# A hybrid encoder layer with routed experts on one core: one more expert load ahead, gathers moved between units, meta tokens loaded later, the last scaling in another order with GpSimd

## The chip, the cores and the metric

One core of one Trainium2 chip runs the whole kernel. The metric is the device time of one execution in microseconds (us), lower is better. All data is float32; where the kernel wants more accuracy than one fp32r product gives, it splits a number into a high part (fp32r) and the remainder.

## What is computed

256 tokens of width 2048, with 16 learned meta tokens ahead of them. One layer:

```python
h = concatenate([meta, x])                                   # 272 x 2048
u, yg, q, k, v = split(rmsnorm(h, norm1_g) @ w_in)
mixed = [rg_lru(u, yg) , diff_attention(q, k, v)]            # 1024 + 1024 columns
h = h + mixed @ w_out
xt = rmsnorm(h, norm2_g)
g_idx = top_1(xt @ rg_w + rg_b)                              # one of 4 groups
top_2 experts of that group by xt @ re_w + re_b
for e in range(16):                                          # SwiGLU, D 2048, F 512
    y += gate[:, e] * ((silu(xt @ w_gate[e]) * (xt @ w_up[e])) @ w_down[e])
out = rmsnorm(h + y, final_norm_g)[:, 16:]
```

The sixteen experts' weights are 12 MB each (three matrices of 4 MB), 192 MB in all; the projections add 56 MB.

## The kernel before, in words

**Engines and their program orders.** The program is written engine by engine; each engine goes through its own list in order, and semaphores tie the lists together. `block.sync` (SP) issues nearly all DMAs, in one fixed order; a wait in it holds back everything behind it. `block.scalar` (ACT) issues the small parameter loads at the start and, before the change, the load of the meta tokens `metan`.

**Start.** SP loads x into `h_res` in two pieces (`x_in[0]`, `x_in[1]`), then the first weight chunk `raw[0]` in two halves, then further chunks. PE turns x (`turn_x`, 16 column blocks), and between blocks 5 and 6 it turns the meta tokens (L1637 to L1640). ACT and DVE write the turned x as `xt_hi` and `xt_lo`; ACT makes the high part of the first weight half (`hi_half`, L713), and then PE starts on the products of the projections (L1626, L1627, L1631), which fill it up to about 290 us. DVE makes the scaled meta tokens (L1010) from what PE turned.

**Output projection.** It takes 16 loads (`load_out`) through three of the ring buffers. `mix_hi` and `mix_lo` are its inputs. While it runs, SP also issues the first expert loads, into buffers that are free by then.

**Expert loads.** Each expert needs 12 loads of 1 MB: 8 for gate and up (two for every two of the 8 steps of `hidden`), 4 for down. They are numbered 0 to 191 in the order of the list `LOADS`; `load_static(n)` waits until the place of load n is free (`S.pair_used`, counted up by PE) and issues it. 14 places take turns (`SLOTS`). The loads in `ONCE` get a place of their own that is used once, and load 19 (`LATE`) the first time a fifteenth place, over constants that are no longer needed once the table of units is made (`tab_ready`, set by DVE at L1512); so SP waits for `tab_ready` ahead of load 19, and all later loads stand behind that wait.

**Units.** A unit is one expert with up to 64 tokens. `unit_hidden(k)` is 8 steps of gate and up products (L1978); with them go the sums of the unit before (`combine`, L2005), which DVE adds to `h_res` (L1409; for the first unit L1422). `unit_down(k)` turns the result (`turn`), waits for `h_ready` and runs 4 steps of down products (L1995). The tokens of four units (a quad) are gathered by matrix products with a selection matrix: 8 gathers a quad (`gather(n)`, L1940), and ACT writes each into `x_t` (L900). `x_t` lies in the place of `mix_hi`. The gathers of the next quad are spread over the four units of this one by the tuple `split` in `next_gathers`: of a unit's gathers the first two are `early` (around `turn`, while PE would wait for ACT and DVE), the others `late` (after the second down step). Gathers 8 to 15 are those of the second quad.

**End.** Units A = 14 and B = 15 are run together in `last_two`. B's down products go in halves of columns (`half_down(f, b)`), whose loads are halves too (512 KB, L579). `sums_a(m)` and `sums_b(m)` bring the results to the tokens, DVE adds them (`add`, L1409), and `last_rest(i)` (L1567) makes the low part that `sums_b` needs. ACT squares the finished rows (L970) after it has written the two high parts (L965), and takes the root; DVE inverts it (`root_out`) and writes the output halves with `whole(t, j)` (L1594). One of the four halves goes another way: DVE multiplies it by the gain ahead of time (L1578), ACT scales it (L979). SP stores each half (L583).

Of the kernel before, what the change touches and what calls it, by code (L numbers as in the profile page):

```python
# [8 lines left out]
P = 128  # L9
# [30 lines left out]
ONCE, LATE = (10, 12, 13), 19  # L40
# [101 lines left out]
def build(nc, x, meta_tokens, norm1_g, w_in, conv_w, conv_b, gate_a_w, gate_a_b, gate_x_w, gate_x_b,  # L142
# [3 lines left out]
    with ExitStack() as ctx:  # L146
# [88 lines left out]
        def small(name, shape, dt=F32):  # L235
# [22 lines left out]
                   place("w_resid0", [P, 2, PW], F32, H_AT)[0], place("w_resid1", [P, 2, PW], F32, H_AT + SLOT_BYTES)[0]]  # L258
# [115 lines left out]
        def next_gathers(k):  # L374
# [4 lines left out]
            split = (0, 0, 3, 6, GROUPS) if g == 0 else (0, 2, 4, 6, GROUPS)  # L379
# [81 lines left out]
        def _(sp_e):  # L461
# [10 lines left out]
            for i in range(2):  # L472
                cs = slice(i * KC // 2, (i + 1) * KC // 2)
                eng.dma_start(raw[0][:, cs, :], qkv_src(0, 0)[:, cs, :]).then_inc(raw_in[0] if i else x_in[2], 16)
            load_qkv(0, 1)
# [66 lines left out]
            for q in range(OUT_RING + 2, N_OUT):  # L542
                load_out(q)
                if q - OUT_RING - 2 < WREG_SLOTS:
                    load_static(q - OUT_RING - 2)
            for ns, freed in (((7, 8), N_OUT - 2), ((9, 10), N_OUT - 1), ((11, 14, 15, 16), N_OUT)):
# [7 lines left out]
            for n in range(17, X_AT):  # L554
                load_static(n)
# [29 lines left out]
            eng.wait_ge(yout_ready, 1)  # L585
            store(0, 1)
            eng.wait_ge(scaled, 1)
            store(0, 0)
            eng.wait_ge(yout_ready, 2)
            store(1, 1)  # L590
            eng.wait_ge(yout_ready, 3)
            store(1, 0)
# [83 lines left out]


        @block.scalar
        def _(eng):
            for r, src in ((ROW_G1, norm1_g[0].rearrange("(c p) -> c p", p=P)),  # L680
# [8 lines left out]
                if r == ROW_G1:  # L689
                    eng.dma_start(metan[:, :], meta_tokens).then_inc(meta_in, 16)  # L690
# [286 lines left out]
            eng.wait_ge(y_rstd, 1)  # L977
            eng.wait_ge(by_gain, 1)
            eng.activation(yout[:, 0, 0:D // 2], yout[:, 0, 0:D // 2], ACT.Copy, scale=stat[:, YRS:YRS + 1]).then_inc(scaled, 1)  # L979

        @block.vector
        def _(eng):
# [591 lines left out]
            for m in range(4):  # L1574
                if m == 1:
                    eng.wait_ge(fgain_out, 4)
                    eng.wait_ge(S.added, 4 * B + 1)
                    eng.tensor_tensor(yout[:, 0, 0:D // 2], h_res[:, 0, 0:D // 2], fgain[:, 0:D // 2], ALU.mult)\  # L1578
                       .then_inc(by_gain, 1)
# [24 lines left out]
            whole(1, 0)  # L1604

        @block.tensor
        def _(eng):
# [29 lines left out]
            eng.wait_ge(meta_in, 16)  # L1637
            for c in range(KC):
                ins = eng.transpose(ps[:, 7, c * NM:(c + 1) * NM], metan[:, c * P:(c + 1) * P], ident[0:NM, 0:NM])
# [573 lines left out]
```

## Time and profile before

| what | value |
|---|---|
| median of 3 runs | 867.6 us (867.58 to 869.16) |
| time of the profiled execution | 868.27 us |
| its span in the profile | 866.4 us |
| PE busy | 832.3 us, 96% |
| DVE busy | 420.0 us, 48% |
| ACT busy | 276.6 us, 32% |
| GpSimd (POOL) busy | 46.9 us, 5% |
| read from memory | 263.69 MB |

The profiled execution took 868.27 us by its own clock, 1.9 us more than its span; it lies 0.7 us above the median. Busy time of PE is that of its matmuls, which are pipelined, so a share near 100% alone doesn't say that PE sets the time. `PEld` is PE's load of weights. Times in the rows are us from the start of the span, MB are 1,000,000 bytes, and a load of 1024 KB is 1.049 MB.

### The profile page before, as it was taken

The numbers are of one execution on the slowest core, as the hardware profiler recorded it, in microseconds if no ns is written. First come the engines' busy times: TensorE is split into PE (matmuls) and PEld (weight loads), VectorE is DVE, ScalarE is ACT, GpSimd is POOL, SyncE is SP. The second block draws the span as 40 slices with busy tenths as digits, with TensorE's granted clock in tenths as the row PEclk, the third lists the DMA queues.
The fourth block names the chain that finished last, engine by engine and source line by source line (L and its number), as shares of the span: only waits on it lengthen the run. The fifth ranks groups of instructions, "written<-read, shape, count | busy, mean of one in ns | idle before, by whom it ended". The sixth has DMA issues, their size and how long they took to land.

```text
span 866.4 us, 12396 instructions
## 1 busy us (share of the span) xinstructions
PE 832.3 (96%) x4968; PEld 547.9 (63%) x4968; DVE 420.0 (48%) x653; ACT 276.6 (32%) x438; POOL 46.9 (5%) x77
## 2 busy tenths in 40 slices
PE   8999999999999999999999999999999999898984
PEld 7999999999999988896443444434443344233331
DVE  5876666667888855647174222322233222312307
ACT  6644444436777643454110111101110111001113
POOL 2200000001322400000000000000000000000000
PEclk9999999999999999999999999999999999999997
DMA  9755555566565479669999999999999999999993
GB/s 251 166 149 144 143 145 146 145 179 178 163 194 158 144 282 341 243 245 394 416 365 419 421 422 419 422 421 422 421 422 421 421 421 421 422 420 421 422 415 137
DMA packets 128064, 266.42 MB, mean 307 GB/s; under 512 B 9634, under 2 KB 93699, under 8 KB 103939
## 3 DMA queue, kind: packets, MB, share of 16 engines
q1 hardware_dynamic: 127810, 265.63, 82.0%
q8 instruction: 31, 0.51, 0.2%
q10 hardware_dynamic: 210, 0.18, 0.1%
q14 instruction: 13, 0.11, 0.0%
HBM read 263.69 MB, written 2.10 MB: 307 GB/s over the span
## 4 chain that ended last, share of the span: by engine, by line
PE 79%; DMA 14%; DVE 3%; ACT 1%; issue 1%; SPq 0%; DVEq 0%; ACTq 0%
PE ps L1978 20%; PE ps L1995 10%; PE ps L1631 9%; PE ps L1626 9%; PE ps L1627 9%; PE ps L1830 7%; DMA w_late<-in_exp_w_up 6%; PE ps L2005 4%; PE ps L1838 3%; DMA w_slot<-in_exp_w_down 3%; DMA w_slot<-in_exp_w_up 3%; PE ps L1940 2%; DMA h_res<-in_x 1%; PE ps L1715 1%; PE ps L1693 1%; DMA raw<-in_w_in 1%
## 5 line engine op out<-in xcount | busy, mean ns | idle before, releaser
L1978 PE MATMUL ps<-w_slot,x_t 128*64 128x512 f32 x960 | 239.7, 600 | 5.6 <-DMA w_slot<-in_exp_w_up 4.9
L1626 PE MATMUL ps<-xt_hi,w_hi 128*128 128x272 f32 (+1 forms) x640 | 162.6, 290 | 1.6 <-ACT w_hi L713 1.6
L1627 PE MATMUL ps<-xt_lo,w_hi 128*128 128x272 f32 (+1 forms) x640 | 159.4, 285 | 0.0
L1978 PEld LDWEIGHTS ps<-w_slot,x_t 128*64 128x64 f32 x960 | 75.5, 136 | 125.8 <-issue 125.1
L987 DVE TENSOR_TENSOR w_lo<-raw,w_hi 128x2048 fp32r<-128x2048 f32 x55 | 125.5, 2285 | 32.3 <-ACT w_hi L695 32.1
L1409 DVE SCALAR_TENSOR_TENSOR h_res<-ps,gates,h_res 128x1024 f32<-128x1024 f32 x60 | 76.8, 1283 | 126.2 <-PE ps L2005 126.2
L695 ACT ACTIVATE w_hi<-raw 128x2048 fp32r<-128x2048 f32 x55 | 105.3, 1915 | 99.2 <-DMA raw<-in_w_in 59.1
L1626 PEld LDWEIGHTS ps<-xt_hi,w_hi 128*128 128x128 f32 x640 | 120.4, 188 | 4.7 <-issue 2.5
L1627 PEld LDWEIGHTS ps<-xt_lo,w_hi 128*128 128x128 f32 x640 | 120.5, 188 | 0.3
L1995 PE MATMUL ps<-w_slot,h_f 128*64 128x512 f32 x424 | 97.8, 606 | 7.8 <-DVE h_f L1441 7.5
L922 ACT ACTIVATE gu_sb<-ps,tok 128x512 f32<-128x512 f32 x16 | 11.0, 688 | 237.7 <-PE ps L1978 237.7
L1631 PE MATMUL ps<-xt_hi,w_lo 128*128 128x272 f32 (+1 forms) x640 | 85.3, 285 | 0.0
L1631 PEld LDWEIGHTS ps<-xt_hi,w_lo 128*128 128x128 f32 x640 | 81.0, 188 | 0.4 <-issue 0.4
L1995 PEld LDWEIGHTS ps<-w_slot,h_f 128*64 128x64 f32 x424 | 35.1, 138 | 59.5 <-issue 47.6
L1402 DVE TENSOR_TENSOR y_lo<-ps,y_hi 128x1024 fp32r<-128x1024 f32 x15 | 18.3, 1223 | 92.7 <-ACT y_hi L916 92.7
L1830 PE MATMUL ps<-w_hi,mix_hi 128*128 128x512 f32 (+1 forms) x144 | 50.8, 368 | 0.0
L1830 PE MATMUL ps<-w_hi,mix_lo 128*128 128x512 f32 (+1 forms) x144 | 50.5, 366 | 0.0
L916 ACT ACTIVATE y_hi<-ps 128x1024 fp32r<-128x1024 f32 x15 | 15.4, 1024 | 96.0 <-PE ps L1995 96.0
L2005 PEld LDWEIGHTS ps<-y_hi,back 64*128 64x128 f32 x120 | 11.2, 183 | 49.2 <-issue 23.5
L900 ACT ACTIVATE x_t<-ps,g2pc 128x256 f32<-128x256 f32 x64 | 25.6, 478 | 25.4 <-PE ps L1940 25.0
L1838 PE MATMUL ps<-w_lo,mix_hi 128*128 128x512 f32 (+1 forms) x144 | 32.7, 369 | 0.0
L1438 DVE SCALAR_TENSOR_TENSOR gu_t<-th,ps 128x256 f32<-128x256 f32 x16 | 6.8, 422 | 52.7 <-ACT th L924 52.7
(292 smaller groups left out, 879.9 us busy)
## 6 DMA issues: line engine op xcount, KB each, us to landing
w_slot<-in_exp_w_gate SPq DMA_DIRECT2D x62, 1024.0 KB, 18.0
w_slot<-in_exp_w_up SPq DMA_DIRECT2D x58, 1024.0 KB, 17.6
w_slot<-in_exp_w_down SPq DMA_DIRECT2D x53, 1024.0 KB, 19.1
raw<-in_w_in SPq DMA_DIRECT2D x39, 1024.0 KB, 5.8
raw<-in_w_out SPq DMA_DIRECT2D x16, 1024.0 KB, 5.1
w_late<-in_exp_w_up SPq DMA_DIRECT2D x6, 1024.0 KB, 17.7
w_late<-in_exp_w_down SPq DMA_DIRECT2D x4, 1024.0 KB, 22.8
w_slot<-in_exp_w_down SPq DMA_DIRECT2D x8, 512.0 KB, 21.2
```

The source lines that it names most:

```text
L695: eng.activation(w_hi[s][:, :, :], raw[s][:, :, :], ACT.Copy).then_inc(hi_ready, 1)
L900: eng.activation(x_row(g, kc), ps[:, (1, 7)[n % 2], j * QUAD * C:(j + 1) * QUAD * C].rearrange("p (u s) -> p u s", u=QUAD), ACT.Copy, scal ...
L987: eng.tensor_tensor(w_lo[s][:, :, :], raw[s][:, :, :], w_hi[s][:, :, :].bitcast(F32), ALU.subtract)\
L1409: return eng.scalar_tensor_tensor(out=h, in0=ps[:, bank:bank + 2, :], scalar=gates[:, t, ds(e, 1)], in1=h, op0=ALU.mult, op1=ALU.add).then ...
L1626: eng.matmul(o, w_hi[s][:, k, :], act_hi[:, k, t0:], start=(k == 0), stop=False, skip_group_check=True)
L1627: eng.matmul(o, w_hi[s][:, k, :], act_lo[:, k, t0:], start=False, stop=False, skip_group_check=True)
L1631: return eng.matmul(ps[:, acc, 0:act_hi.shape[2] - t0], w_lo[s][:, k, :], act_hi[:, k, t0:], start=False, stop=(k == KC - 1), skip_group_c ...
L1830: eng.matmul(o, mix[:, c, t * P:(t + 1) * P], w[:, cols], start=(j + cc + k == 0), stop=False, skip_group_check=True)
L1838: ins = eng.matmul(o, mix_hi[:, c, t * P:(t + 1) * P], w[:, cols], start=False, stop=(j == 3 and cc == 3), skip_group_check=True)
L1978: ins = eng.matmul(ps[side * C:(side + 1) * C, bank, :], x(2 * j + c), w_slot[slots[side]][:, half, c * F:(c + 1) * F], start=(j + c == 0) ...
L1995: ins = eng.matmul(ps[side * C:(side + 1) * C, banks[b], :], h_f[:, f, :], w_slot[slot][:, b, side * F:(side + 1) * F], start=(f == 0), st ...
L2005: ins = eng.matmul(ps[:, bank + side, :], back[rows, t * P:(t + 1) * P], y[rows, i, :], start=(y is y_hi), stop=(y is y_lo))
```

## The change

Four things, in the order of the program:

- Load 0 joins `ONCE` and gets a place of its own, the upper half of `x_t`. The loads 1 to 7 now stand where 0 to 6 stood, load 0 comes after the next to last block of the output projection's chunks, and load 17 is issued with the last group ahead of the expert phase, no longer after the wait for the first pairs.
- No gather is done in unit 1; units 2 and 3 do four each (before: 3 in unit 1, 3 in unit 2, 2 in unit 3).
- The meta tokens are loaded by SP behind the two halves of the first weight chunk, no longer by ACT, and PE turns them after all of x.
- At the end POOL multiplies both lower halves by the gain and ACT scales both; DVE does neither the multiplication nor the fourth `whole`. PE's order of `half_down` and sums changes, and so does the place of `last_rest(1)` in DVE's order.

```diff
-ONCE, LATE = (10, 12, 13), 19
+ONCE, LATE = (10, 12, 13, 0), 19
...
+                   place("w_first", [P, 2, PW], F32, X_END - SLOT_BYTES)[0]]
...
-            split = (0, 0, 3, 6, GROUPS) if g == 0 else (0, 2, 4, 6, GROUPS)
+            split = (0, 0, 0, 4, GROUPS) if g == 0 else (0, 2, 4, 6, GROUPS)
...
         # SP, behind the two halves of raw[0]
+            eng.dma_start(metan[:, :], meta_tokens).then_inc(meta_in, 16)
             load_qkv(0, 1)
...
                 if q - OUT_RING - 2 < WREG_SLOTS:
-                    load_static(q - OUT_RING - 2)
-            for ns, freed in (((7, 8), N_OUT - 2), ((9, 10), N_OUT - 1), ((11, 14, 15, 16), N_OUT)):
+                    load_static(q - OUT_RING - 1)
+            for ns, freed in (((0, 8, 9), N_OUT - 2), ((11, 10), N_OUT - 1), ((14, 15, 16, 17), N_OUT)):
                 eng.wait_ge(chunk_done, OUT0 + freed)
...
-            for n in range(17, X_AT):
+            for n in range(18, X_AT):
                 load_static(n)
...
         # SP, the stores
-            eng.wait_ge(yout_ready, 1)
-            store(0, 1)
-            eng.wait_ge(scaled, 1)
-            store(0, 0)
-            eng.wait_ge(yout_ready, 2)
-            store(1, 1)
-            eng.wait_ge(yout_ready, 3)
-            store(1, 0)
+            for t in range(NT):
+                eng.wait_ge(yout_ready, t + 1)
+                store(t, 1)
+                eng.wait_ge(scaled, t + 1)
+                store(t, 0)
...
         # POOL
+            eng.wait_ge(fgain_out, 4)
+            for t in range(NT):
+                eng.wait_ge(S.added, 4 * B + t + 1)
+                eng.tensor_tensor(yout[:, t, 0:D // 2], h_res[:, t, 0:D // 2], fgain[:, 0:D // 2], ALU.mult).then_inc(by_gain, 1)
...
         # ACT
-                if r == ROW_G1:
-                    eng.dma_start(metan[:, :], meta_tokens).then_inc(meta_in, 16)
...
-            eng.wait_ge(y_rstd, 1)
-            eng.wait_ge(by_gain, 1)
-            eng.activation(yout[:, 0, 0:D // 2], yout[:, 0, 0:D // 2], ACT.Copy, scale=stat[:, YRS:YRS + 1]).then_inc(scaled, 1)
+            for t in range(NT):
+                eng.wait_ge(y_rstd, t + 1)
+                eng.wait_ge(by_gain, t + 1)
+                eng.activation(yout[:, t, 0:D // 2], yout[:, t, 0:D // 2], ACT.Copy, scale=stat[:, YRS + t:YRS + t + 1])\
+                   .then_inc(scaled, 1)
...
         # DVE
             for m in range(4):
-                if m == 1:
-                    eng.wait_ge(fgain_out, 4)
-                    eng.wait_ge(S.added, 4 * B + 1)
-                    eng.tensor_tensor(yout[:, 0, 0:D // 2], h_res[:, 0, 0:D // 2], fgain[:, 0:D // 2], ALU.mult)\
-                       .then_inc(by_gain, 1)
+                if m == 2:
                     last_rest(1)
                 add(S, B, m, B, m % 2, m // 2, SUMS[B][m])
                 if m > 0 and m < 3:
...
             whole(1, 1)
-            whole(1, 0)
...
         # PE, start: the 16 transposes of metan go from behind turn_x(X_FIRST - 1) to behind turn_x(KC - 1)
...
         # PE, end
                 half_down(0, 0)
                 half_down(1, 0)
-                sums_a(0)
-                sums_a(1)
-                sums_a(2)
                 half_down(2, 0)
+                for m in range(3):
+                    sums_a(m)
                 half_down(3, 0).then_inc(y_half, 1)
                 sums_a(3)
                 half_down(0, 1)
                 half_down(1, 1)
                 sums_b(0)
                 half_down(2, 1)
+                sums_b(1)
                 half_down(3, 1).then_inc(S.pair_used, FC)
-                for m in range(1, 4):
+                for m in range(2, 4):
                     sums_b(m)
```

## Rows read from the trace of the kernel before

**Rows 1.** The page: what the DMA engines moved in 40 slices of the span.

```profile
GB/s 251 166 149 144 143 145 146 145 179 178 163 194 158 144 282 341 243 245 394 416 365 419 421 422 419 422 421 422 421 422 421 421 421 421 422 420 421 422 415 137
```

**Rows 2.** Busy time by stretch; the last three columns: granted clock, DMA share, GB/s.

```profile
440.00:445.00 5.00, 4.33 (x22) 1.31 (x20) 3.34 (x4) 0.00 (x0) 0.00 (x0) 1.00 0.99 362
600.00:650.00 50.00, 49.14 (x250) 20.80 (x248) 15.12 (x20) 6.09 (x13) 0.00 (x0) 1.00 1.01 421
```

**Rows 3.** The chain that ended last, late stretches: start, us, what.

```profile
692.63 27.59 DMA w_late<-in_exp_w_up
...
839.60 1.98 PE ps L1995 x8
```

**Rows 4.** Timeline of the start, PE (idle in brackets); L1626's group: busy, mean, idle.

```profile
10.07 1.30 PE L1639 MATMUL ps<-ident,metan 16*128 16x16 f32 x16
...
11.58 2.37 PE L1620 MATMUL ps<-ident,h_res 128*128 128x128 f32 x20 [0.21 <-DMA h_res<-in_x]
...
15.54 0.39 PE L1626 MATMUL ps<-xt_hi,w_hi 128*128 128x256 f32 x1 [1.59 <-ACT w_hi L713]
...
L1626 PE MATMUL ps<-xt_hi,w_hi 128*128 128x272 f32 (+1 forms) x640 | 162.6, 290 | 1.6 <-ACT w_hi L713 1.6
```

**Rows 5.** DMA issues of the start: last column us from issue to landing.

```profile
metan<-in_meta_tokens ACTq DMA_DIRECT2D x1, 128.0 KB, 6.8
raw<-in_w_in SPq DMA_DIRECT2D x1, 512.0 KB, 12.6
```

**Rows 6.** Timeline of the start, SP's DMA issues and DMA rate by stretch.

```profile
1.82 5.37 SPq L474 DMA_DIRECT2D raw<-in_w_in  x2
...
14.00:15.00 1.00, 0.00 (x0) 0.00 (x0) 1.00 (x3) 1.00 (x3) 0.00 (x0) 1.00 1.20 290
```

**Rows 7.** Timeline of SP around the first expert units.

```profile
376.43 0.34 SPq L527 DMA_DIRECT2D w_slot<-in_exp_w_up  x1
...
402.91 0.43 SPq L527 DMA_DIRECT2D w_slot<-in_exp_w_gate  x1
409.89 0.33 SPq L527 DMA_DIRECT2D w_late<-in_exp_w_up  x1
```

**Rows 8.** Issue to landing of the issues at 376.43, 402.91 and 409.89.

```profile
w_slot<-in_exp_w_up SPq DMA_DIRECT2D x1, 1024.0 KB, 4.9
w_slot<-in_exp_w_gate SPq DMA_DIRECT2D x1, 1024.0 KB, 10.7
w_late<-in_exp_w_up SPq DMA_DIRECT2D x1, 1024.0 KB, 6.3
```

**Rows 9.** The chain in unit 1's down steps: a late gather.

```profile
453.24 1.14 PE ps L1940 x8
```

**Rows 10.** Timeline of the end.

```profile
842.16 0.22 PEld L2130 LDWEIGHTS ps<-w_slot,h_f 128*64 128x64 f32 x4 [0.64 <-DMA w_slot<-in_exp_w_down]
...
843.94 0.50 PE L2005 MATMUL ps<-y_hi,back 64*128 64x512 f32 x2 [0.68 <-DVE y_lo L1402]
...
852.57 0.60 ACT L965 ACTIVATE y_hi<-ps 128x512 fp32r<-128x512 f32 x1 [4.47 <-PE ps L2130]
853.07 1.05 ACT L970 ACTIVATE sq_out<-h_res 128x1024 f32<-128x1024 f32 x1
853.23 0.68 DVE L1567 TENSOR_TENSOR y_lo<-ps,y_hi 128x512 fp32r<-128x512 f32 x1
...
855.09 1.27 DVE L1409 SCALAR_TENSOR_TENSOR h_res<-ps,gates,h_res 128x1024 f32<-128x1024 f32 x1
...
...
859.49 2.92 SPq L583 DMA_DIRECT2D out<-yout  x4
```

**Rows 11.** The output tile's stores.

```profile
DMA to landing us min/median/max: 2.6/3.5/4.0
```

**Rows 12.** POOL's groups: last columns busy us and mean ns of one.

```profile
L664 POOL TENSOR_TENSOR gl<-gl,yg_t 128x256 f32<-128x256 f32 x8 | 8.2, 1020 | 0.7
...
L661 POOL TENSOR_TENSOR gl<-yg_t 128x256 f32<-128x256 f32 x8 | 5.1, 632 | 7.9 <-DVE yg_t L1225 7.9
```

More of the change, by code:

```diff
@@ L257, in build @@
                    place("w_once", [P, 2, PW], F32, STAGE + 2 * RING_BYTES + SLOT_BYTES)[0],
-                   place("w_resid0", [P, 2, PW], F32, H_AT)[0], place("w_resid1", [P, 2, PW], F32, H_AT + SLOT_BYTES)[0]]
+                   place("w_resid0", [P, 2, PW], F32, H_AT)[0], place("w_resid1", [P, 2, PW], F32, H_AT + SLOT_BYTES)[0],
+                   place("w_first", [P, 2, PW], F32, X_END - SLOT_BYTES)[0]]
         rank_of = small("rank_of", [P, NT, NE])
@@ L1636, in _ @@
                 turn_x(c)
-            eng.wait_ge(meta_in, 16)
-            for c in range(KC):
-                ins = eng.transpose(ps[:, 7, c * NM:(c + 1) * NM], metan[:, c * P:(c + 1) * P], ident[0:NM, 0:NM])
-            ins.then_inc(rows_turned, 1)
             eng.wait_ge(cols_ready, 1)
@@ L1647, in _ @@
                 turn_x(c)
+            eng.wait_ge(meta_in, 16)
+            for c in range(KC):
+                ins = eng.transpose(ps[:, 7, c * NM:(c + 1) * NM], metan[:, c * P:(c + 1) * P], ident[0:NM, 0:NM])
+            ins.then_inc(rows_turned, 1)
             eng.wait_ge(hi_first, 1)
```

## Prediction, written before the result

> **What bounds the kernel now.** I read the page's line of memory traffic first: 143 to 194 GB/s through the projections, and from slice 22 on nearly always 419 to 422, up to the last slices [rows 1]. So there are two kernels in one: up to about 395 us PE sets the time, and from then on it could be the loads. By stretch: in 600 to 650 PE is busy 49.14 of 50 us and the DMA engines move 421 GB/s, so both look full [rows 2]. The chain of waits decides between them: from 692.63 on it goes 27.59 us at a time through an expert load, and PE's last down step of unit A starts at 839.60 behind its load [rows 3]. An expert unit is 12 loads of 1.049 MB, and at 421 GB/s one load is 2.49 us, a unit 29.9 us. The expert phase is therefore a stream of loads, whose end is where it starts plus loads times 2.49 us plus gaps. What matters are four places: when PE starts (the products of the projections waited 1.6 us in all, and that once, for the first high part [rows 4], so a shift of their start goes 1:1 into everything behind), when the stream becomes continuous, where it thins, and the tail behind the last loads, 839.60 to the end.
>
> **Part 1, the meta tokens.** Before, they came on ACT's queue and landed 6.8 us after their issue, and PE turned them from 10.07 to 11.37, while it waited for the second piece of x anyway (its turns of that piece start at 11.58) [rows 4, 5]. PE's turns end at 13.95, and the first products start at 15.54, after 1.59 us of waiting for the high part of the weights [rows 4]. Two effects of the move:
>
> - 0.131 MB less ahead of x and of the first weight half: at 290 GB/s, the rate of 14 to 15 us [rows 6], 0.45 us, say 0.4 us earlier. Everything up to L713 follows, so the products could start at 15.15.
> - The meta tokens now stand in SP's queue behind both weight halves. The second half was issued behind the first, at about 2.3 us, and took 12.6, so it landed at 14.9 [rows 5, 6]. The bytes ahead of meta plus meta itself are the same total as before, so meta lands where that half landed, at about 14.9. Then PE needs its 1.30 us of transposes [rows 4], to 16.2, and these stand ahead of the first products in PE's order.
>
> So PE starts the products at about 16.15, **+0.6 us**. Bounds: if meta lands before PE has turned x (13.6), the transposes fit into the wait and the 0.4 us are a gain, -0.4; if it lands one whole transfer's spread later (another 0.4), +1.0. I take +0.6, since meta's place in the order is fixed. The rule that bears on this is in the Trainium skill, "DMA: Bandwidth & Descriptors", section "Queues, rings and completion order": a DMA engine takes turns between the queues of SP and ACT, and within one queue it goes in order. By it a small load on ACT's queue passes the large ones of SP, and on SP's it can't; the landing of 6.8 against 12.6 us agrees. It gives no other sum than the one above.
>
> **Part 2, load 0 in a place of its own, load 17 early.** From load 20 on, every load waits for the same earlier load as before (14 places and the late one take turns in the same distance), so the only new thing is that load 17, which waited for the first pair and was issued just ahead of load 18 (402.91) [rows 7], is issued with the group of four ahead of the expert phase. The queue is thin there: a load issued at 376.43 landed in 4.9 us, which is the price of one load with nothing ahead of it [rows 7, 8]. So one more load, 2.49 us of stream, is moved into idle time. But all loads from 19 on stand behind the wait for the table of units, whose end is the issue at 409.89, and this time is DVE's, not the stream's. Load 18, issued at 402.91, landed 10.7 us later, at 413.6; load 19, issued at 409.89, landed after 6.3, at 416.2, right behind it (2.6 us) [rows 7, 8]. With load 17 gone, 18 lands at 411.1, and 19 can't land before 409.89 + 4.9 = 414.8. So of 2.49 us only 416.2 - 414.8 = 1.4 remain; in the rest the stream is dry. **-1.4 us**. Bounds: 0 if a thin stream loses it again a little later (the 362 GB/s at 440 to 445 [rows 2]); -2.5 if the landing lags the engines' own work so much that they never go dry at 409.89. The first is the nearer worry, but there the stream was not empty.
>
> **Part 3, the gathers.** One gather in the late place costs PE 1.14 us [rows 9]; the early ones lie in the wait around `turn` and cost next to nothing. Before, late gathers were one in unit 1, one in unit 2, none in unit 3; now none, two, two. So PE is 1.1 us earlier after unit 1, level after unit 2, and 2.3 us later after unit 3. What hides it: the stream of loads has more work queued than that in units 2 and 3, and PE, the faster of the two, waits for loads from 692.63 on anyway [rows 3], so it has made up for the 2.3 long before the end. **0**. Without that cover it costs 2.3 us.
>
> **Part 4, the end**, all against the landing of the last loads, and all with [rows 10]:
>
> - PE now does `half_down(2, 0)` ahead of `sums_a(0)`. Half loads are 1.24 us apart; the second one was there at 842.16, so the third comes at 843.4, and with its 0.94 us (half of a pair's 1.9) `sums_a(0)` starts at 844.34, before 843.94: +0.4. DVE's three adds, `last_rest(0)` and `sums_b(0)` follow it.
> - `sums_b(1)` now stands ahead of `half_down(3, 1)`, in place of waiting. The sums of both wait for DVE's low part (which the 0.4 delays to 849.4, by adding up the instructions), so most of this fits into a wait: `half_down(3, 1)` ends, and ACT's second high part starts, at about 852.75 instead of 852.57, +0.2 with the 0.4 in it.
> - DVE no longer multiplies by the gain (1.2 us), but `last_rest(1)` went behind the add of m = 1 and, which matters, behind the mean of row block 0, which waits for ACT's first square. ACT squares only after that high part: before, 853.07 plus 1.05 and 0.2 for the accumulator. So `last_rest(1)` starts at 853.07 + 0.2 + 1.25 = 854.5 instead of 853.23, ends at 855.2, and the sums behind it give the add of m = 2 at 856.0. Before, it ran at 855.09, as DVE was late by the multiplication. Net **+0.9 us**.
> - From that add to the first store nothing changes: 859.49 - 855.09 = 4.4 us, so the first store at 860.4.
> - The four stores land 2.6 us after issue for the first and 4.0 for the last [rows 11]; issued within 2.92 us, they land about 1.3 us apart, at the rate of the transfers. So the time ends with first store + 2.6 + 3 x 1.3, and that DVE saves its fourth `whole` (1.28 us) is worth nothing: the last store is not what ends it.
> - POOL: 632 ns for 128x256, so 2.5 us for 128x1024, 5.1 for both; begun by 852, done at 857, before ACT needs it (860). The upper bound, from the row of 1020 ns: 4.1 each, done at 860.2 [rows 12]; then up to +0.9 on top.
>
> Bounds of the tail: -0.15 (if the mean does not hold up `last_rest(1)`, the add of m = 2 comes at 854.95) and +1.8 (with POOL). I take +0.9.
>
> By the Trainium skill, "SBUF — State Buffer", section "Who interferes with whom", GpSimd and a DVE instruction with two SBUF inputs can't run at once; the later one waits for the whole of the other. That rule speaks against the change, as `whole(0, 1)` is such an instruction; by the 2.5 us row the two don't meet.
>
> **Sum.** +0.6 - 1.4 + 0 + 0.9 = +0.1. The profiled execution took 868.27, so it would take 868.4; against the median of 867.6 that is **867.7 us**. About 0.2%, 1.7 us, is what a measurement of this kernel can tell from no change, so I forecast no change, made of one gain and two losses.
>
> **Rivals.**
>
> - *Both losses absent*: meta lands in time (-0.4), the tail is level (-0.15), load 17 brings 1.4: 867.6 - 2.0 = 865.6. For it: PE has 1.59 us of wait at the start to hide in. Against: the byte count at 14.9 us, and DVE's order, which is written down. Either one alone leaves it inside 0.2%.
> - *The stream takes the whole load, or more*: the 362 GB/s after 435 us show that it is thin longer than at 409.89; a whole load and a part of those gaps (14% over 20 us is 2.8 us, half of it 1.4) would be -3.9, sum -2.4: 865.2. Against: those gaps end before unit 1's gathers could free anything, for the most part.
> - *The thin stream loses PE's time*: if a load must be issued not 4.9 but some 8 us ahead to keep the engines full, then the late gathers of units 2 and 3 aren't covered: +2.3, and the 1.4 is lost: 867.6 + 0.6 + 0.9 + 2.3 = 871.4. For it: at 440 to 445 there were transfers under way and still only 362 GB/s. Against: from 460 us on it is 420. It decides (slower than 869.3) from 0.2 us of uncovered time with the 1.4 lost, or 1.6 with it kept.
> - *POOL meets `whole`*: +0.9 in place of nothing: 868.6, no change.
>
> **How the numbers follow.** Forecast (no change) 0.35; POOL 0.05, also no change; both losses absent 0.16 and the larger gain of the stream 0.14, faster; the thin stream 0.20, of which half lies beyond 869.3 (slower 0.10) and half within (same 0.10), and another 0.08 for slower through a start or a tail at its upper bound. What is left, 0.02, goes to faster. That makes faster 0.32, same 0.50, slower 0.18. The likeliest case's own range is 866.4 to 869.0 (start 0 to +1.0, stream -2.0 to -0.5, tail +0.3 to +1.3, not all at one end). The range for 8 in 10 reaches to the faster cases and part of the slower one: 865.1 to 869.7.
>
> **What would show it.** Start: the 16 transposes of meta stand behind a wait for their DMA and end at about 16.1, and L1626 starts right behind them. Stream: load 19 lands 4.9 us after its issue, and everything to the last down step is about 0.8 us earlier than before (838.8). Gathers: L1940 twice in the late place of units 2 and 3, with the loads unharmed. Tail: L1567's second run at 1.3 us behind ACT's high part, first store 20.8 us behind PE's last down step of A (before 19.9, from 839.60). It would be wrong if meta lands before 14 us, if 19 lands in over 6 us, or if `last_rest(1)` follows ACT's high part at once.

## The result: slower, 871.9 against 867.6 us, and the profile after

| what | before | after |
|---|---|---|
| median | 867.62 us (6 runs) | 871.88 us (6 runs, 870.27 to 875.62) |
| ratio, 95% interval | | 1.0049 [1.0031, 1.0067] |
| profiled execution, its span | 868.27, 866.4 us | 870.27, 868.5 us |
| first products of the projections | 15.54 | 16.31 |
| issue of load 19, behind `tab_ready` | 409.89 | 411.69 |
| from there to PE's last down step of A | 429.71 | 428.30 |
| from there to the first store | 19.89 | 21.59 |
| from there to the end of the span | 6.91 | 6.92 |

The lower four rows add up to the span. Against my terms of +0.6, -1.4, +0.9 and 0 the profiled execution shows +1.80, -1.41, +1.70 and 0: two terms are larger than forecast. That the -1.41 equals the forecast is luck of this one profile: the same stretch takes 428.03 to 430.04 us in the nine profiles below without part 2, and 429.17 in the second profile of the changed kernel. The sum is +2.1, while the medians differ by 4.3: the profiled execution is the fastest of the six of after, so the experiments below are read with their medians beside them.

The start, timeline of PE after (answers to [rows 4]):

```profile
9.93 2.38 PE L1618 MATMUL ps<-ident,h_res 128*128 128x128 f32 x20 [2.08 <-DMA h_res<-in_x]
15.15 1.23 PE L1644 MATMUL ps<-ident,metan 16*128 16x16 f32 x16 [2.85 <-DMA metan<-in_meta_tokens]
16.31 0.58 PE L1624 MATMUL ps<-xt_hi,w_hi 128*128 128x256 f32 x1
...
19.03 0.41 PE L1624 MATMUL ps<-xt_hi,w_hi 128*128 128x256 f32 x1
...
21.01 0.28 PE L1625 MATMUL ps<-xt_lo,w_hi 128*128 128x256 f32 x1
```

The second piece of x is turned 1.65 us earlier, not 0.4 as in my sum. Its issue to landing, before and after:

```profile
h_res<-in_x SPq DMA_DIRECT2D x1, 1280.0 KB, 10.2
h_res<-in_x SPq DMA_DIRECT2D x1, 1280.0 KB, 8.5
```

The meta tokens land at 15.1, close to the forecast, so all that was won is waited for there: 2.85 us of idle PE, where my numbers gave about 1.3 (turns of x done at 13.6, landing at 14.9). The first product comes at 16.31, near the forecast of 16.15. But then a product takes 0.41 us instead of 0.28. The granted clock by stretch (third column from the end) says why:

```profile
15.00:16.00 1.00, 0.85 (x14) 0.86 (x14) 0.10 (x1) 1.00 (x3) 0.00 (x0) 1.00 1.20 290
16.00:17.00 1.00, 1.00 (x8) 0.96 (x8) 0.59 (x2) 0.99 (x4) 0.00 (x0) 0.54 1.20 290
17.00:18.00 1.00, 1.00 (x7) 1.00 (x7) 1.00 (x2) 0.29 (x1) 0.00 (x0) 0.50 1.20 291
18.00:19.00 1.00, 1.00 (x6) 1.00 (x6) 1.00 (x3) 0.40 (x1) 0.00 (x0) 0.50 1.19 290
19.00:20.00 1.00, 1.00 (x9) 1.00 (x8) 1.00 (x4) 1.00 (x1) 0.00 (x0) 0.75 1.19 290
```

From 16.1 to 19.5 us TensorE runs at 1.2 GHz, behind 2.85 us without work and the short transposes of the meta tokens. The same point of the program is 2.18 us behind the kernel before at 46 us. This is what the Trainium skill, "TensorE: Matmul & The Clock Gate", section "HAM oscillation — how this bites in real kernels", tells of waits for a DMA: the work behind them starts at the low clock. The trace agrees in this profile: 0.50 behind this wait, 1.00 in the same stretch of before. It doesn't always happen, as after_again shows below.

The meta tokens' and load 19's issue to landing (answers to [rows 5, 8]):

```profile
metan<-in_meta_tokens SPq DMA_DIRECT2D x1, 128.0 KB, 8.9
```

```profile
w_late<-in_exp_w_up SPq DMA_DIRECT2D x1, 1024.0 KB, 4.9
```

Issued at 6.18 and at 411.69: landed at 15.1 (forecast 14.9), and 4.9 us after issue, as forecast (6.3 before). The stretches of [rows 2]:

```profile
440.00:445.00 5.00, 4.66 (x24) 1.46 (x24) 3.53 (x4) 0.00 (x0) 0.00 (x0) 1.00 0.97 377
600.00:650.00 50.00, 49.14 (x248) 20.81 (x246) 16.34 (x21) 7.04 (x14) 0.00 (x0) 1.00 1.01 421
```

And the chain ([rows 3, 9]):

```profile
482.12 2.11 PE ps L1938 x16
...
512.80 2.10 PE ps L1938 x16
...
750.23 29.67 DMA w_slot<-in_exp_w_up
```

Two late gathers stand in each of units 2 and 3 now, as forecast; PE is later there and meets the loads again only from 750 on, not from 692.

The end (answers to [rows 10]):

```profile
843.82 1.08 PE L2128 MATMUL ps<-w_slot,h_f 128*64 128x512 f32 x4 [0.17 <-DMA w_slot<-in_exp_w_down]
844.83 0.51 PE L2003 MATMUL ps<-y_hi,back 64*128 64x512 f32 x2
...
852.41 4.68 POOL L679 TENSOR_TENSOR yout<-h_res,fgain 128x1024 f32<-128x1024 f32 x2 [549.22 <-DVE h_res L1412]
...
853.44 0.60 ACT L966 ACTIVATE y_hi<-ps 128x512 fp32r<-128x512 f32 x1 [5.28 <-PE ps L2128]
853.93 1.05 ACT L971 ACTIVATE sq_out<-h_res 128x1024 f32<-128x1024 f32 x1
...
855.10 0.15 DVE L1584 TENSOR_SCALAR stat<-stat 128x1 f32<-128x1 f32 x1 [1.40 <-ACT sq_out L971]
...
855.17 0.68 DVE L1570 TENSOR_TENSOR y_lo<-ps,y_hi 128x512 fp32r<-128x512 f32 x1
855.91 0.29 PEld L2003 LDWEIGHTS ps<-y_hi,back_b 64*128 64x128 f32 x2 [3.40 <-DVE y_lo L1570]
855.91 0.80 PE L2003 MATMUL ps<-y_hi,back_b 64*128 64x512 f32 x2 [2.52 <-DVE y_lo L1570]
...
856.50 0.63 PE L2003 MATMUL ps<-y_lo,back_b 64*128 64x512 f32 x2
...
857.17 1.28 DVE L1412 SCALAR_TENSOR_TENSOR h_res<-ps,gates,h_res 128x1024 f32<-128x1024 f32 x1 [1.32 <-PE ps L2003]
...
861.58 2.94 SPq L585 DMA_DIRECT2D out<-yout  x4
```

DVE waits 1.40 us for ACT's first square with the mean, and `last_rest(1)` stands behind it: that is the forecast mechanism. PE then waits 2.52 us for the low part, and here too the clock has fallen: the sums take 0.63 us instead of 0.40, and the add of m = 2 starts 2.0 us behind the start of `last_rest(1)` instead of 1.5.

### The profile page after: what moved, and what is told of

It is laid out like the page before. It is cut to its first block, busy times and chain, and to the rows that moved or that the text cites. A ratio compares the mean times of both kernels' runs of the same rounds, so it can differ in the third digit from the quotient of the medians.

```text
span 868.5 us, 12398 instructions
## 1 busy us (share of the span) xinstructions
PE 832.2 (96%) x4968; PEld 548.4 (63%) x4968; DVE 417.8 (48%) x651; ACT 277.9 (32%) x439; POOL 49.4 (6%) x79
## 4 chain that ended last, share of the span: by engine, by line
PE 86%; DMA 8%; DVE 3%; ACT 1%; issue 1%; SPq 1%; ACTq 0%; DVEq 0%
PE ps L1976 23%; PE ps L1993 11%; PE ps L1624 9%; PE ps L1629 9%; PE ps L1625 9%; PE ps L1828 7%; PE ps L2003 4%; DMA w_slot<-in_exp_w_up 3%; PE ps L1836 3%; PE ps L1938 3%; DMA w_slot<-in_exp_w_down 3%; DMA metan<-in_meta_tokens 1%; PE ps L1713 1%; PE ps L1691 1%; PE ps L1986 1%
## 5 line engine op out<-in xcount | busy, mean ns | idle before, releaser
L679 POOL TENSOR_TENSOR yout<-h_res,fgain 128x1024 f32<-128x1024 f32 x2 | 4.7, 2364 | 549.2 <-DVE h_res L1412 549.2
```

## The experiments

Each median is beside the kernel before on the same chip, with the ratio's 95% interval. The four parts alone came first.

**m1_meta: part 1 alone.**

```diff
-            (ACT) if r == ROW_G1: eng.dma_start(metan[:, :], meta_tokens).then_inc(meta_in, 16)
+            (SP, behind raw[0]) eng.dma_start(metan[:, :], meta_tokens).then_inc(meta_in, 16)
 (PE) the 16 transposes of metan from behind turn_x(X_FIRST - 1) to behind turn_x(KC - 1)
```

> The kernel before with part 1 alone: the meta tokens loaded by SP behind the first weight chunk and turned last. Sum theory (each part costs by itself what the profile of the whole change shows for it: start +1.8, load 17 early -1.4, end +1.7, gathers nothing): the products start at 16.3 us, PE's clock falls to 1.2 GHz there for some 3 us, and the time is +1.8 us (869.4). Order-only theory (as predicted, the clock no part of it): +0.6 to +0.8.

870.88 us, 1.0020 [1.0004, 1.0035]. Slower by more than the later start (products at 16.08, 0.54 us later than in before): 1.5 us behind the first product the clock falls, and it is at 0.50 from 18 to 21 us. At 46 us PE is 2.09 us behind before.

```profile
14.99 1.16 PE L1645 MATMUL ps<-ident,metan 16*128 16x16 f32 x16 [2.69 <-DMA metan<-in_meta_tokens]
...
17.00:18.00 1.00, 1.00 (x9) 1.00 (x8) 1.00 (x2) 0.06 (x1) 0.00 (x0) 0.81 1.19 288
18.00:19.00 1.00, 1.00 (x6) 1.00 (x6) 1.00 (x4) 0.50 (x1) 0.00 (x0) 0.50 1.19 290
```

**m2_load0: part 2 alone.**

```diff
-ONCE, LATE = (10, 12, 13), 19
+ONCE, LATE = (10, 12, 13, 0), 19
 (the place w_first and SP's order of the loads, as in the change)
-            for n in range(17, X_AT):
+            for n in range(18, X_AT):
```

> The kernel before with part 2 alone: load 0 in the upper half of x_t, load 17 early, gathers as before. Sum theory: load 19 lands 4.9 us after its issue, -1.4 us (866.2). Thin-stream theory (the stream needs its queue, and with less of it is uneven from run to run): between 0 and +2, with a spread of the runs above 1 us.

867.94 us, 0.9987 [0.9973, 1.0001]. Load 19 lands 4.8 us after issue, 1.5 us sooner. What reaches the end is 0.5 us by the medians and 1.1 us by the ratio, whose interval goes from -2.3 to +0.1 us. How a lead can get lost: the landing of the late place, counted from the issue of load 19, for loads 19, 34, 49, 64 and 184, is 6.3, 46.6, 85.1, 122.4 and 422.2 before; the mean over the nine profiles without part 2 is 6.3, 46.2, 84.6, 121.9 and 421.9, over the eight with it in which load 19 landed early 4.8, 45.4, 83.9, 121.3 and 421.7. In the means the lead goes from 1.5 us to 0.8, 0.7, 0.6 and 0.2. Behind load 19 single profiles of a group lie 1 to 3 us apart (420.5 to 422.5 and 420.4 to 423.6 at the last of these loads), so the figure at the end, above all, is inside the spread.

**m3_gathers: part 3 alone.**

```diff
-            split = (0, 0, 3, 6, GROUPS) if g == 0 else (0, 2, 4, 6, GROUPS)
+            split = (0, 0, 0, 4, GROUPS) if g == 0 else (0, 2, 4, 6, GROUPS)
```

> The kernel before with part 3 alone: no gather in unit 1, four each in units 2 and 3. Sum theory: 0, as PE has the slack by 690 us. Thin-stream theory (the 2.2 us that the median of the changed kernel lies above what its parts give comes from later releases in units 2 and 3): +1 to +3, and uneven runs.

868.63 us, 0.9999 [0.9982, 1.0015]: nothing, as forecast. This profile, whose start is that of the kernel before, shows something else: the clock falls at 12.4 us, behind a wait for x, and the turns of x take 3.66 us instead of 2.37. The products still start at 15.52, because PE waited for ACT there anyway:

```profile
11.55 3.66 PE L1620 MATMUL ps<-ident,h_res 128*128 128x128 f32 x20 [1.71 <-DMA h_res<-in_x]
...
15.52 0.53 PE L1626 MATMUL ps<-xt_hi,w_hi 128*128 128x256 f32 x1 [0.30 <-ACT w_hi L713]
```

So with the meta tokens in their old place, the idle time ahead of the products hides such a fall. The start also varies without any edit to it: in the eight profiles with the start of before, p1's filler included, the first product comes between 14.93 and 16.75 us.

**m4_end: part 4 alone.**

```diff
-            (DVE, ahead of add m = 1) eng.tensor_tensor(yout..., fgain..., ALU.mult); last_rest(1)
+            (DVE, ahead of add m = 2) last_rest(1)
+            (POOL) for t in range(NT): eng.tensor_tensor(yout..., fgain..., ALU.mult)
 (PE) half_down(2, 0) ahead of sums_a(0), sums_b(1) ahead of half_down(3, 1)
```

> The kernel before with part 4 alone: POOL, ACT, DVE, PE and the stores at the end as after the change. Sum theory: first store 21.5 us behind PE's last down step of unit A, before 19.9, so +1.7 us (869.3), of it 0.9 by the order and the rest by PE's clock at 1.2 GHz for the last sums. Order-only theory: +0.9 (868.5).

870.06 us, 1.0017 [0.9999, 1.0036]. From the last down step of A to the first store 21.12 us, +1.2; without the low clock the add of m = 2 starts 1.5 us behind `last_rest(1)`:

```profile
855.07 0.15 DVE L1584 TENSOR_SCALAR stat<-stat 128x1 f32<-128x1 f32 x1 [1.40 <-ACT sq_out L971]
...
855.14 0.68 DVE L1570 TENSOR_TENSOR y_lo<-ps,y_hi 128x512 fp32r<-128x512 f32 x1
...
856.22 0.40 PE L2003 MATMUL ps<-y_lo,back_b 64*128 64x512 f32 x2
...
856.66 1.29 DVE L1412 SCALAR_TENSOR_TENSOR h_res<-ps,gates,h_res 128x1024 f32<-128x1024 f32 x1 [0.83 <-PE ps L2003]
```

The four medians differ from theirs of before by +2.5, -0.5, +0.2 and +1.6, together +3.8; by the ratios it is +1.7, -1.1, -0.1 and +1.5, together +2.0. The changed kernel once more, beside the next three:

**after_again: the changed kernel, unedited.**

```diff
 (no edit)
```

> The changed kernel once more, beside the same runs of the kernel before as the three below. Sum theory: the parts gave +1.7 (meta), -1.1 (load 0), 0 (gathers) and +1.5 (end), so +2.1 us, ratio about 1.0025. Interaction theory: +4.3 as in the first timing, ratio 1.005, since a part costs more beside the others.

871.15 us, 1.0044 [1.0031, 1.0056]. In this profile the clock stays up at the start; products at 16.01, end 21.10 us behind the last down step. The low clock is there in some executions and not in others.

**m5_awake: part 1, with filler products in the wait for the meta tokens.**

```diff
+            keep_running(24)
             eng.wait_ge(meta_in, 16)
```

> Part 1 alone, with 24 idle products of 128x128 (2.7 us) in PE's list ahead of the wait for the meta tokens, so that PE works while it waits. If the lower clock after the wait is the larger half of the cost: the clock stays at 2.4 GHz, the products start at about 16.3 us as with part 1 alone, and the time is +0.8 against the kernel before instead of +1.7 to +1.8. If it is the wait alone: no better than part 1 alone.

870.26 us, 1.0029 [1.0017, 1.0040]. I had sized the filler wrongly: each product is two instructions, so it was 48 instructions and 5.5 us, not 2.7, and pushed the products to 18.50. The clock stayed up behind it. Nothing follows for the time; n3_awake12 repeats it at half the size.

**m6_rest_first: part 4, with `last_rest(1)` ahead of the mean.**

```diff
             for m in range(4):
-                if m == 2:
-                    last_rest(1)
                 add(S, B, m, B, m % 2, m // 2, SUMS[B][m])
+                if m == 1:
+                    last_rest(1)
```

> Part 4 alone, but DVE makes the second low part (last_rest(1)) right behind the add of m = 1, ahead of the mean that waits for ACT's first square. If that wait is what the end costs: the low part follows ACT's high part at once, the add of m = 2 comes 1.3 us earlier or more (PE's sums are at the full clock again), and the time is +0.1 to +0.4 against the kernel before. If PE's order is what costs: +1 or more remains.

868.07 us, 1.0003 [0.9993, 1.0012]. The end is back at 19.99 us, with all the rest of part 4 in place:

```profile
852.45 0.60 ACT L966 ACTIVATE y_hi<-ps 128x512 fp32r<-128x512 f32 x1 [5.27 <-PE ps L2128]
...
853.08 0.69 DVE L1570 TENSOR_TENSOR y_lo<-ps,y_hi 128x512 fp32r<-128x512 f32 x1 [0.36 <-ACT y_hi L966]
...
854.12 0.15 DVE L1584 TENSOR_SCALAR stat<-stat 128x1 f32<-128x1 f32 x1 [0.35 <-ACT sq_out L971]
```

So part 4's loss is that one line, and POOL's work costs nothing.

**m7_load0_end: parts 2 and 4 with that mend, A's sums as before.**

```diff
-                half_down(2, 0)
                 for m in range(3):
                     sums_a(m)
+                half_down(2, 0)
```

> The kernel before with load 0 (part 2) and the end of m6, but with PE's order of unit A's sums as before (half_down(2, 0) behind them); meta tokens and gathers as before. If the reasons hold: -1.1 from load 0 and -0.4 to -0.6 from the end, so -1.6 us (ratio 0.998).

868.82 us, 1.0010 [0.9999, 1.0021]. The end is 20.34 us, 0.35 above m6: the new place of `half_down(2, 0)`, which I had counted as a loss of 0.4, is if anything a gain when `last_rest(1)` is early. The profile has one idle of 1.2 us of PE at 346 us that names no releaser. No conclusion for part 2.

**n1_no_meta and n2_no_end: the whole change without part 1, and without part 4.**

```diff
 n1: the four places of part 1 as before
 n2: the places of part 4 (SP's stores, POOL, ACT, DVE, PE in last_two) as before
```

> The changed kernel with the meta tokens as before (parts 2, 3 and 4 alone). Additive theory (the medians of the parts by themselves were +2.5 meta, -0.5 load 0, +0.2 gathers, +1.6 end, together +3.8 for the +3.3 and +4.3 measured): +1.3 us against the kernel before. Interaction theory (with the start shifted nothing more is lost elsewhere): +2 or more.

> The changed kernel with the end as before (parts 1, 2 and 3 alone). Additive theory: +2.2 us. Interaction theory: +1 or less, or over +3.

n1 869.33 us, 1.0015 [1.0003, 1.0027]; n2 870.89 us, 1.0028 [1.0017, 1.0040]. By the medians of the parts (+1.3 and +2.2) they add up. By the ratios they would be +0.3 and +0.5 us, against +1.3 and +2.4 here, and n2's lies outside its interval. So that the parts simply add is not shown; p3 below says more. n1's profile (871.57 us, above its median) has the low clock at another place, behind a wait for an expert load:

```profile
830.80 5.36 PE L1977 MATMUL ps<-w_slot,x_t 128*64 128x512 f32 x16 [2.36 <-DMA w_slot<-in_exp_w_up]
...
833.00:834.00 1.00, 1.00 (x6) 0.46 (x5) 0.00 (x0) 0.00 (x0) 0.00 (x0) 0.50 1.05 434
```

In the profile of after the same 16 products:

```profile
829.79 3.67 PE L1976 MATMUL ps<-w_slot,x_t 128*64 128x512 f32 x16 [1.26 <-DMA w_slot<-in_exp_w_up]
```

1.26 us of wait and no fall of the clock, 3.67 instead of 5.36 us, 1.7 us less. In n1 PE then no longer waits for the last loads but sets the end itself: the first store is 453.0 us behind the issue of load 19, against 450.6 in m4, whose end is the same. The clock also falls where it costs nothing that shows: in before at 757.9 us, where 16 down products take 5.38 us, and not in after:

```profile
757.57 5.38 PE L1995 MATMUL ps<-w_slot,h_f 128*64 128x512 f32 x16 [1.38 <-DVE h_f L1441]
758.17 3.71 PE L1993 MATMUL ps<-w_slot,h_f 128*64 128x512 f32 x16 [1.38 <-DVE h_f L1444]
```

Both profiles then wait for the same load and go on at 770.08 and 770.06 us, behind 0.24 and 1.29 us of idle.

**n3_awake12: part 1, with 24 filler instructions.**

```diff
+            keep_running(12)
             eng.wait_ge(meta_in, 16)
```

> Part 1 alone with 12 idle products ahead of the wait for the meta tokens, 2.65 us by the trace of the 24 before (5.3 us), so that they end before the tokens land and PE has worked all the while. If the lower clock is most of what part 1 costs: no stretch at 1.2 GHz after the wait, +0.6 to +0.8 against the kernel before. If it is the wait alone: as part 1 alone, +1.7 to +2.5.

867.33 us, 0.9988 [0.9977, 0.9998]. No low clock, although the products still start at 16.19:

```profile
12.13 2.84 PE L1609 MATMUL ps<-ident 128*128 128x128 f32 x24
15.09 1.16 PE L1646 MATMUL ps<-ident,metan 16*128 16x16 f32 x16
16.19 0.39 PE L1625 MATMUL ps<-xt_hi,w_hi 128*128 128x256 f32 x1
...
18.00:19.00 1.00, 1.00 (x11) 1.00 (x10) 1.00 (x4) 0.32 (x1) 0.00 (x0) 1.00 1.19 289
```

It should have been 0.65 us slower than before and was not. At 170 us PE is still 0.64 late; at 203 us it is 0.36 early. In before PE waits at 201 us, in n3 it doesn't:

```profile
201.45 0.72 PE L1768 MATMUL ps<-xc,g_w 128*128 128x272 f32 x2 [0.91 <-DVE xc L1202]
```

DVE is late there through the high part of a weight chunk whose load took 6.8 us from issue to landing (5.9 in p1, below). 0.8 us behind that issue, one packet of 16 KB of program code is read (queue "instruction"). In 12 of the first 18 profiles it lies 0.7 to 0.9 us behind the issue, and each of these has the wait, of 0.49 to 0.91 us; in the six with filler it lies elsewhere (0.7 to 1.1 us ahead of the issue in five), and none has the wait. The step from +0.64 to -0.36 is 1.0 us, so the trace itself gives 0.36 us of gain; the ratio says 1.0, with an interval from 0.2 to 2.0.

**n4_act_last: part 2, and the meta tokens last on ACT's queue, turned behind x.**

```diff
 (ACT, behind all params)
+            eng.dma_start(metan[:, :], meta_tokens).then_inc(meta_in, 16)
```

> The kernel before with load 0 (part 2), and the meta tokens on ACT's queue but as its last load, turned by PE behind all of x as in the change; gathers and end as before. If what part 1 costs is its place in SP's queue, the tokens land ahead of 12 us here, PE does not wait for them, and as x lands up to 1.6 us earlier without them ahead of it, the products start at 14.5 us instead of 15.5: with load 0 -1.5 us (0.998). If the small packets of ACT's queue hold x up as much as before: only load 0's -0.5.

868.35 us, 1.0006 [0.9997, 1.0016]. The earliest start of all, 14.86, and load 19 out at 409.17, 0.7 earlier; the last down step is at 839.25 against 839.60. In this one profile, half of what was won at the start and the whole of part 2 are gone by the last loads. PE idles for 2.99 us ahead of the second piece of x, and the clock stays up.

**p1_awake_only: nothing of the change, 12 filler instructions.**

```diff
+            keep_running(6)
             eng.wait_ge(hi_first, 1)
```

> Nothing of the change; only 12 filler products of 128x128 on TensorE (about 1.4 us) ahead of its wait for the first high part, where it waits 1.6 us anyway. If the gain of n3_awake12 (ratio 0.9988) comes from filler ahead of the first products, it must show here too, and larger, since the start isn't 0.6 us later: ratio 0.998, 866.3 us. If the kernel before has nothing to gain there (its granted clock is at 2.4 GHz when its first products start) and 0.9988 was a draw of the spread, the ratio is 1.000 within 0.001.

868.22 us, 0.9997 [0.9986, 1.0008]. In the profile the products start 1.2 us later, mostly because the clock fell ahead of them, as in m3: the turns of x take 3.91 us instead of 2.37. The wait at 201 us is gone: PE is 0.35 us behind at load 19, as 1.2 less 0.9. The time shows no gain by filler alone, so n3's 0.9988, 1.0 us where its own trace gives 0.36, was probably in part a draw of the spread.

**p2_awake_load0, p3_mended, p4_awake_end: the mends together.**

```diff
 p2: n3_awake12 with part 2
 p3: the whole change, with keep_running(12) of n3 and last_rest(1) as in m6
 p4: p3 without parts 2 and 3
```

> Parts 1 and 2 with the 24 filler products of n3_awake12. Additive theory: n3_awake12 is worth -0.7 to -1.0 us and part 2 -0.5, so 866.6 to 866.9, ratio 0.9983. Rival, that the saving at load 19 is lost whenever PE and the stream drift apart by less than the 1.5 us: no more than n3_awake12 alone, 0.9988. Second rival, that 0.9988 was a draw of the spread and the start is truly 0.6 us late: ratio 1.0000.

> The whole change with two mends: the 24 filler products ahead of the wait for the meta tokens, and last_rest(1) right behind the add of m = 1, ahead of the mean of row block 0. If the loss of the change is the low clock behind the wait (1.4 to 2 us) and last_rest behind the mean (1.2 to 1.7 us), both go: the measured +3.3 to +4.3 less 3.0 to 3.5, so ratio 1.000 to 1.001 at most, and with the gain of n3_awake12 as low as 0.9985. If the loss lies in the combination of parts (an interaction that the single parts don't show), it stays above 1.002.

> Parts 1 and 4 with the two mends, without part 2 and the gathers. n3_awake12 plus m6_rest_first: -0.7 to -1.0 and +0.1 to +0.2, so 0.9989 to 0.9993. If both were draws of the spread and the start is 0.6 us late: 1.0008. Against p3_mended it tells what part 2 is worth in the mended kernel: p3_mended 0.5 us faster if the saving at load 19 stays, level if it is given back by the last loads.

p2 867.31 us, 0.9993 [0.9984, 1.0002]; p3 868.00 us, 0.9998 [0.9989, 1.0007]; p4 868.49 us, 1.0006 [0.9997, 1.0016]. p3 decides the main question: with two mends, one line moved and one line of filler, the whole change is level with the kernel before. The two mends by themselves were worth 2.8 us (m1 against n3) and 1.2 us (m4 against m6), together 4.0, and the whole change had lost 3.8 to 4.3: there is no third cause of that size. But the filler does more than keep the clock up, it also removes the wait at 201 us. It isn't faster either. Part 2's worth stays open: p3 is 0.5 us faster than p4 by the medians, which is what I had named for a lead that stays, p2 is no faster than n3, and both pairs of intervals overlap.

**q2_fill_at_x: the whole change, filler where it doesn't cover the wait for the meta tokens.**

```diff
+            keep_running(6)
             eng.wait_ge(cols_ready, 1)
             eng.wait_ge(x_in[1], 16)
```

> The whole change, with 12 filler products of 128x128 (1.4 us) in PE's wait for the second piece of x, so the 2.8 us of waiting for the meta tokens stay as they are. It tells apart two things that the filler of p3_mended does at once: it covers the wait for the meta tokens, and it moves PE's later code by 12 or 24 instructions, and with it a 16 KB load of code, which otherwise lies 0.5 to 0.75 us behind the issue of a weight load near 188 us; in every kernel where it lies there PE waits 0.5 to 0.9 us for DVE at 201 us, and in the six with filler it lies ahead of the issue and PE doesn't wait. If the loss of the start is the clock alone: ratio as the changed kernel, 1.0044 to 1.0049, products again at 1.2 GHz behind the meta tokens in some profiles, and the code load makes no difference. If the place of the code counts: the wait at 201 us is gone, 0.7 us less, ratio 1.0036 to 1.0041. If filler anywhere ahead keeps the clock up: no low clock, ratio 1.0020 or less.

872.83 us, 1.0057 [1.0044, 1.0071].

```profile
15.37 1.16 PE L1645 MATMUL ps<-ident,metan 16*128 16x16 f32 x16 [2.98 <-DMA metan<-in_meta_tokens]
...
18.00:19.00 1.00, 1.00 (x7) 1.00 (x7) 1.00 (x4) 0.21 (x1) 0.00 (x0) 0.50 1.19 289
```

The clock falls although there was filler 4 us earlier, and the wait at 201 us is gone, as the moved code packet would have it. But the time is above that of the changed kernel, not 0.7 us below; in this profile PE waits 2.08 us for a load at 830 us and the clock falls behind that too (the same 16 products take 5.36 us). In the time the interval reaches only the first expectation; the moved code, whose wait is gone from the trace, brought nothing that shows there.

Where the time sits, from one profiled execution of each: the issue of load 19 is at 409.0 to 411.2 us (mean 410.0) in the eight kernels with the meta tokens as before; at 410.20, 411.33, 411.69, 413.32 and 414.24 in the five with part 1 and its wait uncovered (after_again, q2, after, m1, n2), of which the last two have an idle of 1.1 and 1.6 us at 348 us as well, as m7 has one of 1.2 without part 1; at 409.24 to 410.12 in the four with the wait filled; and at 409.17 in n4 and 411.92 in m5, with its filler of twice the size.

## Why the prediction was wrong, step by step

**The failed step is the start, +0.6 us.** I took what a wait costs to be its length. The landing (15.1 for 14.9) and the first product (16.31 for 16.15) came as worked out. But 128 KB less ahead of x brought x and the first weight half 1.7 and 1.6 us earlier, not 0.4, so that PE idles for 2.69 to 3.05 us ahead of the meta tokens instead of the 1.3 that my numbers gave; why x gained so much stays open. This wait stands directly ahead of the longest busy stretch, and in four of the five profiles in which it is uncovered (after, m1, n2, q2; not in after_again) TensorE's clock falls to 1.2 GHz in the products behind it, which costs 1.4 to 1.6 us. Measured: +0.5 to +2.7 us at 46 us of the span. At the issue of load 19 it is +2.1 us in the mean of the five, and +1.7 without the idles at 348 us, which part 1 isn't shown to cause. My upper bound for this step was +1.0, so the range was too short at just this end. Of the mend by filler (412.2 to 409.6 at load 19), 0.5 to 0.9 us are not the clock but the wait at 201 us, which goes when the filler moves the code. q2 moves the code too, leaves the wait for the meta tokens open, and is no faster than the changed kernel. Nor does a shift of the start go 1:1 into everything behind: in after, PE is 2.18 us behind at 170 us and 1.79 at 203 us, as it waits 0.49 us there where before waits 0.91.

**The end, +0.9 us, right in mechanism and too small.** `last_rest(1)` behind the mean and the square: shown by m6, which takes the whole of it back. It measured +1.2 us in m4 and +1.7 in the profile of after. The difference has two terms: ACT's high part came 0.3 us later than my sum of the instructions ahead of it, and where the clock had fallen (after alone, of the five profiles with this wait of 2.52 us) the sums behind cost another 0.5. I bounded the end with +1.8 for another reason (POOL) and gave that little weight. POOL took 2.34 us each (forecast 2.5) and met nothing.

**The stream, -1.4 us, right at load 19 and too large at the end.** Load 19 landed 4.7 to 4.9 us after issue in eight of ten profiles with part 2 (7.5 in p2 and q2). But a lead at load 19 isn't a lead at the last load: in the means it halves within 15 loads, and at load 184 0.2 us is left, less than the spread there. In time part 2 is worth something between nothing and about 1 us: 0.5 by the medians of m2, 1.1 by its ratio, nothing in p2 against n3, 0.5 in p3 against p4. My lower bound, 0 by a thin stream losing it again, is as good a reading of the runs as half of the term. Why the stream gives it back isn't settled: PE isn't ahead of the loads in units 1 to 3, and places come free by PE's pace there, but no experiment isolated this.

**The gathers, 0:** right (m3).

**The rivals.** "The thin stream loses PE's time" had about the right number, 871.4, for the wrong reason: its 2.3 us of gathers are covered (m3). "Both losses absent" and "the stream takes more" did not happen. POOL did not meet `whole`. The mechanism that decided, a wait that costs the clock behind it, was not among them; with it, the two losses outweigh the gain.

**The median.** Where the profile shows +2.1 and the medians +4.3, the rest isn't shown by that profile. n1 and q2 show one candidate, a fall of the clock at 830 us worth 1.7 us. The mean granted clock was measured in the unprofiled executions too: 0.989 in the profiled one of after, and 0.987 in four of the other five. 0.002 of the span is 3.5 us more at 1.2 GHz, which costs up to 1.7 us where no wait hides it. So more falls of the clock fit a part of the rest, but not all of it: the slowest, 875.62 us, has 0.991.

## What to carry to other kernels

Price a wait of TensorE by its length and by what stands behind it: moving 1.6 us of idle to 2.9 us right ahead of dense work cost more through the clock than through the delay, and filler in that wait took it back. The same fall of the clock costs nothing where PE waits for a load or for another engine soon behind it, so ask what stands behind the busy stretch too. When an instruction is moved in an in-order engine's program, look one further than what it now stands behind: the mean was short, but it waited for a square that waited for the high part. And a lead in a stream of transfers is worth only what still shows at its last transfer.

## What the runs showed of the hardware

- TensorE's clock fell to 1.2 GHz behind idle time of 1.4 us and more, and in other profiles it didn't at the same places. At the start it fell behind 2.85 us in after and 2.69 us in m1, and not behind 2.69 us in after_again or 2.99 us in n4; behind 1.56 us in p1 and not behind 1.55 us in n1. At 787 us, behind the same 1.38 us of wait for DVE, it fell in nine of the nineteen profiles. At 830 us it fell behind 2.36 and 2.08 us (n1, q2) and in no other profile, where the wait is 0.7 to 1.3 us. At the last sums it fell behind 2.52 us in after and not in m4, after_again, n1 and q2.
- 16 products of 512 columns that take 3.7 us otherwise took 5.4 us in such a stretch (830 us in n1 and q2, 757 us in before).
- One packet of 16 KB of code, 0.7 to 0.9 us behind the issue of a 1 MB load, goes with a landing after 6.4 to 6.8 us instead of 5.7 to 5.9 us, and 0.5 to 0.9 us of PE's wait 13 us later. In before the rate dips to 203 GB/s between 193.00 and 193.25 us, 1.5 us ahead of that landing. A load is there only when all engines have done their share (the Trainium skill, "DMA: Bandwidth & Descriptors", section "Why a DMA increments its semaphore by 16 and not by 1"), which would fit one engine being late; the traces here don't tell the engines apart. 12 profiles against 6, and q2, speak for the packet, and no run moved it alone.
